# The gate's second product and the decays' one-hot product, with high and low parts stacked on the contraction rows

### What does this kernel compute?

```
# block 1: gate of the gated linear attention, rank 16
g_lr = h @ w_in[:, 8192:8208]                       # (256, 16)
gate_logit = g_lr @ gla_w_gate2 + gla_b_gate        # (256, 1024)
log_a = maximum(log_sigmoid(gate_logit) / 16, -1)
# block 2: decays of the state-space mixer, 16 heads
a_cum = cumsum(dt * a)                              # per chunk and head
lmat = exp(a_cum[l] - a_cum[s])                     # lower triangle only
```

### What was edited?

The operand rows are stacked: high part, low part and again high part of one factor at rows 0, 32 and 64, against high, high and low part of the other. The columns of `glr` are loaded three times, so that its product comes out at the three places (80 rows; the rows between hold neighbouring columns and meet zero rows of `wg2`). Then `gate2` is one fp32r matmul of 80 rows for each 256 columns in place of one in float32. In the decays, `adt2` holds the 16 columns twice, 48 wide, so the high part is at row 0 and the low part at row 32 of `csP`, and one matmul of 48 rows replaces two of 16 rows.

```diff
-    add("glr", w_in, KC, [(8192, 16)], "thin", "h1", chunk=16)
+    add("glr", w_in, KC, [(8192, 32), (8192, 32), (8192, 16)], "thin", "h1", chunk=16)
...
-    ("ma1", 0): ["sg_mix"],
+    ("ma1", 0): ["sg_mix"], ("ma4", 0): ["gate_zero"], ("pa2", 0): ["gate_w"], ("q0", 0): ["gate_g"],
...
         def gate2(i):
...
-            p.wait_ge(s_wg2, 16)
-            p.wait_ge(*evacuated("glr"))
+            p.wait_ge(s_wgp, 1)
+            p.wait_ge(s_glp, 1)
             for j in range(2):
-                t = mm(b[:, 256 * j:256 * j + 256], wg2[0:16, (2 * i + j) * 128:(2 * i + j + 1) * 128], glrT, True, True)
+                t = mm(b[:, 256 * j:256 * j + 256], wg2P[:, (2 * i + j) * 128:(2 * i + j + 1) * 128], glrP, True, True)
...
-            mm(b[0:16, 0:128], adt[:, 0:16], triu, True, True)
-            mm(b[0:16, 128:256], adt[:, 16:32], triu, True, True).then_inc(u.full_sem, 1)
+            mm(b[0:48, 0:128], adt2[:, 0:48], triu, True, True)
+            mm(b[0:48, 128:256], adt2[:, 48:96], triu, True, True).then_inc(u.full_sem, 1)
...
-                    o, l = b[:, 256 * j:256 * j + 256], sel[:, 4 * g + j2 + j, :]
-                    mm(o, l, csh, j == 0, False, share=True)
-                    t = mm(o, l, csl, False, True, share=True)
+                    t = mm(b[:, 256 * j:256 * j + 256], sel[:, 4 * g + j2 + j, :], csP, True, True)
...
+        def gate_w():
+            a.wait_ge(s_wg2, 48)
+            to_v.add(act(wg2P, wg2, ACT.Copy))
+        def gate_g():
+            a.wait_ge(*evacuated("glr"))
+            to_v.add(act(glrP, glrT, ACT.Copy))
...
-            tt(glrT, ps[set_of["glr"]][0][0:16, 0:256], rb[0:16, :], ALU.mult).then_inc(s_accfree[set_of["glr"]], 1)
+            tt(glrT, ps[set_of["glr"]][0][0:80, 0:256], rb[0:80, :], ALU.mult).then_inc(s_accfree[set_of["glr"]], 1)
...
+        def gate_zero():
+            v.wait_ge(s_used, after("ma3"))
+            v.memset(wg2, 0.0).then_inc(s_wgz, 1)
+        def gate_w():
+            heard()
+            lo_part(wg2P[64:80, :], wg2[64:80, :], wg2P[64:80, :]).then_inc(s_wgp, 1)
+        def gate_g():
+            heard()
+            lo_part(glrP[32:48, :], glrT[32:48, :], glrP[32:48, :]).then_inc(s_glp, 1)
...
-            ts(adt, adt, -1.0, ALU.mult).then_inc(s_adt, 1)
+            t = own.add(ts(adt, adt, -1.0, ALU.mult))
+            v.wait_ge(s_x3h, 8)
+            z = own.add(v.memset(adt2, 0.0))
+            v.wait_ge(s_cst, 16)
+            tt(sel1, ident[0:48, 0:16], ident[0:48, 32:48], ALU.add)
+            step(z)
+            step(t)
+            for c in (0, 32):
+                z = v.tensor_copy(v3(adt2, 48)[:, :, c:c + 16], v3(adt, 16))
+            z.then_inc(s_adt, 1)
...
-            lo_part(csl, u.ap[0:16, 0:256], csh).then_inc(u.free_sem, 1)
+            lo_part(csP[32:48, :], u.ap[32:48, 0:256], csP[32:48, :]).then_inc(u.free_sem, 1)
...
-        e.dma_start(wg2, I["gla_w_gate2"][0]).then_inc(s_wg2, 16)
+        e.wait_ge(s_wgz, 1)
+        for r in (0, 32, 64):
+            e.dma_start(wg2[r:r + 16, :], I["gla_w_gate2"][0]).then_inc(s_wg2, 16)
```

More of the change, by code:

```diff
@@ L297, in build @@
     st = tile("st", K0 + 7.75, [128, 256])
-    glrT = tile("glrT", K0 + 8.75, [16, 256])
+    glrT = tile("glrT", K0 + 8.75, [80, 256])
     dg = tile("dg", K0 + 9.75, [128, 256])
+    glrP = tile("glrP", K0 + 9.75, [80, 256], R)
     dtb = tile("dtb", K0 + 10.75, [128, 16])
@@ L332, in build @@
     tmpG = tile("tmpG", G, [128, 2048])
-    wg2 = tile("wg2", G + 8, [16, 1024])
+    wg2 = tile("wg2", G + 8, [80, 1024])
+    wg2P = tile("wg2P", G + 12, [80, 1024], R)
     v_t = tile("v", DD, [128, 2, D])
@@ L393, in build @@
     zs = tile("zs", G, [128, 2, 1024])
-    csh = tile("csh", G + 14, [16, 256], R)
-    csl = tile("csl", G + 15, [16, 256], R)
-    sel = tile("sel", M + 8, [16, 16, 128], R)
+    csP = tile("csP", G + 14, [48, 256], R)
+    adt2 = tile("adt2", G + 15, [128, 96])
+    sel1 = tile("sel1", G + 15.375, [48, 16])
+    sel = tile("sel", M + 8, [48, 16, 128], R)
     ncs, suf = dl1, do1[:, 0:16]
@@ L458, in build @@
     s_x, s_xt = [sem("xin%d" % j) for j in range(5)], [sem("xtok%d" % j) for j in range(4)]
-    s_sgw, s_sgln, s_wg2 = sem("sgw"), sem("sgln"), sem("wg2")
+    s_sgw, s_sgln, s_wg2, s_wgz = sem("sgw"), sem("sgln"), sem("wg2"), sem("wgz")
     s_mem, s_memf, s_x2nd = [sem("mem%d" % tb) for tb in range(2)], [sem("memf%d" % j) for j in range(4)], sem("x2nd")
@@ L463, in build @@
     s_ones, s_xr, s_swt = sem("ones"), sem("xr"), sem("swt")
+    s_wgp, s_glp = sem("wgp"), sem("glp")
     s_h1, s_vsn, s_ya, s_qs, s_ks, s_yb = sem("h1"), sem("vsn"), sem("ya"), sem("qs"), sem("ks"), sem("yb")
@@ L1412, in ssd_sums @@
             full(u)
-            to_v.add(act(csh, u.ap[0:16, 0:256], ACT.Copy))
+            to_v.add(act(csP, u.ap[0:48, 0:256], ACT.Copy))
         def ssd_rows():
             full(use["ssd_cb2"][1])
-            a.wait_ge(s_cst, 16)
-            act(sel, bc(ident[0:16, 0:16].unsqueeze(2), [16, 16, 128]), ACT.Copy).then_inc(s_sel, 1)
+            a.wait_ge(s_adt, 1)
+            act(sel, bc(sel1.unsqueeze(2), [48, 16, 128]), ACT.Copy).then_inc(s_sel, 1)
         def ssd_decays(g):
@@ L1477, in scalar_program @@
             "x_squares1": lambda: x_squares(1), "x_norm": x_norm, "vs0_out": lambda: evac_vs(0, (0, 1)), "sg_norm0": lambda: root("sg0"), "sg_norm1": lambda: root("sg1"),
-            "sg_mix": sg_mix, "gate_log": gate_log, "gate_exp": gate_exp,
+            "sg_mix": sg_mix, "gate_w": gate_w, "gate_log": gate_log, "gate_exp": gate_exp,
             "gate_exp_spans0": lambda: gate_exp_spans(0), "gate_exp_spans4": lambda: gate_exp_spans(4),
@@ L1507, in evac @@
                 evac_ma(i)
+            elif name == "glr":
+                gate_g()
             elif kind == "og":
@@ L2625, in vector_program @@
             "x_squares1": lambda: x_squares(1), "x_norm": x_norm, "x_spread": x_spread, "sg_mask": sg_mask, "sg_norm0": lambda: sg_norm(0),
-            "sg_norm1": lambda: sg_norm(1), "sg_mix": sg_mix, "gate2_0": lambda: gate2(0), "gate2_1": lambda: gate2(1),
+            "sg_norm1": lambda: sg_norm(1), "sg_mix": sg_mix, "gate_zero": gate_zero, "gate_w": gate_w, "gate_g": gate_g, "gate2_0": lambda: gate2(0), "gate2_1": lambda: gate2(1),
             "gate2_2": lambda: gate2(2), "gate2_3": lambda: gate2(3), "gate_log": gate_log, "gate_la": gate_la,
@@ L2806, in pool_program @@
         e.dma_start(dsk, on_all(I["d_skip_2"][0])).then_inc(s_rows, 16)
-        e.wait_ge(s_used, after("ma3"))
-        e.dma_start(wg2, I["gla_w_gate2"][0]).then_inc(s_wg2, 16)
+        e.wait_ge(s_wgz, 1)
+        for r in (0, 32, 64):
+            e.dma_start(wg2[r:r + 16, :], I["gla_w_gate2"][0]).then_inc(s_wg2, 16)
         e.wait_ge(s_used, after("pb1"))
```

### What does the profiler show before the change?

The page is one execution under the profiler, slowest core; times in us unless marked ns, Lnnn a source line. Parts: engine busy times, 40 slices in busy tenths (PEclk is TensorE's granted clock), DMA queues, the critical chain, the costliest instruction groups (busy, mean ns, idle before and its releaser), DMA issues.

```text
span 2086.5 us, 26154 instructions
## 1 busy us (share of the span) xinstructions
PE 2074.2 (99%) x10916; PEld 1772.2 (85%) x10916; DVE 1450.1 (69%) x1717; ACT 957.5 (46%) x940; POOL 12.5 (1%) x27
## 2 busy tenths in 40 slices
PE   9999999999999999999999999999999999999999
PEld 7888888878888888878888888888888888888887
DVE  5776686445566767678888545888854768887676
ACT  6443353244434455465554434445443434444542
POOL 0000000000000000000000000000000000000000
PEclk9999999999999999999999999999999999999999
DMA  9766556445566775545656555655655554554463
GB/s 331 218 186 192 162 174 201 151 161 184 180 188 217 242 258 185 174 149 165 218 182 201 182 192 191 198 186 182 201 189 205 176 178 146 186 174 141 132 238 115
DMA packets 299974, 392.80 MB, mean 188 GB/s; under 512 B 12688, under 2 KB 217536, under 8 KB 298704
## 3 DMA queue, kind: packets, MB, share of 16 engines
q1 hardware_dynamic: 296400, 374.50, 55.3%
q0 software_dynamic: 2736, 14.53, 1.9%
q10 hardware_dynamic: 720, 2.11, 0.3%
HBM read 389.01 MB, written 2.10 MB: 187 GB/s over the span
## 4 chain that ended last, share of the span: by engine, by line
PE 55%; DVE 1%; ACT 0%; issue 0%; DVEq 0%
PE ps L609 53%; PE pm L609 2%; PE pm L612 1%; DVE y L1595 0%; DVE lnt L1595 0%; ACT xt L1060 0%; DVE y L1587 0%; DVE bst L2544 0%; DVE st L2551 0%; DVE xt L1587 0%; DVE xt L1595 0%; DVE st L1595 0%; DVE dg L1591 0%; DVE st L1625 0%; DVE st L1592 0%
## 5 line engine op out<-in xcount | busy, mean ns | idle before, releaser
L1587 DVE TENSOR_TENSOR wl<-raw,wh 128x2048 fp32r<-128x2048 f32 (+2 forms) x364 | 807.4, 2225 | 384.0 <-ACT wh L1060 383.6
L1060 ACT ACTIVATE wh<-raw 128x2048 fp32r<-128x2048 f32 (+2 forms) x364 | 676.0, 1860 | 581.7 <-PE ps L609 558.2
L609 PE MATMUL ps<-xt,wh 128*128 128x512 f32 (+1 forms) x2752 | 668.2, 390 | 0.2 <-ACT wh L1060 0.2
L609 PEld LDWEIGHTS ps<-xt,wh 128*128 128x128 f32 (+1 forms) x2752 | 495.5, 187 | 95.1 <-issue 2.7
L609 PE MATMUL ps<-wh,xt 128*128 128x512 f32 x1664 | 405.0, 392 | 5.2 <-DVE xt L1595 2.1
L609 PEld LDWEIGHTS ps<-xt,wl 128*128 128x128 f32 (+1 forms) x2720 | 359.0, 190 | 20.1 <-DVE wl L1587 0.2
L609 PEld LDWEIGHTS ps<-wh,xt 128*128 128x128 f32 x1664 | 310.1, 188 | 73.0 <-issue 7.2
L609 PE MATMUL ps<-xt,wl 128*128 128x256 f32 (+1 forms) x2720 | 365.7, 282 | 0.0
L609 PE MATMUL ps<-wl,xt 128*128 128x512 f32 x832 | 211.3, 389 | 1.1 <-DVE wl L1587 1.1
L609 PEld LDWEIGHTS ps<-wl,xt 128*128 128x128 f32 x832 | 155.5, 188 | 35.0 <-DVE wl L1587 3.0
L609 PE MATMUL ps<-wh,ach 128*128 128x512 f32 x352 | 137.0, 389 | 0.0
(11 more groups left out here) (322 smaller groups left out, 1303.8 us busy)
## 6 DMA issues: line engine op xcount, KB each, us to landing
raw<-in_w_in SPq DMA_DIRECT2D x146, 1024.0 KB, 5.4
raw<-in_ffn_w_up SPq DMA_DIRECT2D x84, 1024.0 KB, 5.2
raw<-in_ffn_w_down SPq DMA_DIRECT2D x40, 1024.0 KB, 5.0
raw<-in_w_out SPq DMA_DIRECT2D x32, 1024.0 KB, 5.2
raw<-in_w_proj_b SPq DMA_DIRECT2D x16, 1024.0 KB, 5.3
raw<-in_w_proj_a SPq DMA_DIRECT2D x8, 1024.0 KB, 5.4
raw<-in_xa_wk SPq DMA_DIRECT2D x4, 1024.0 KB, 5.2
raw<-in_xa_wq SPq DMA_DIRECT2D x4, 1024.0 KB, 4.9
```

What stands on the lines that cost most here:

```text
L609: return p.matmul(out, l, r, start=start, stop=stop, skip_group_check=share)
L1060: return a.activation(out, in_, func, bias=bias, scale=scale)
L1587: return v.tensor_tensor(out, a, b, op)
```

### How long did it take before?

| | |
|---|---|
| time, median of 3 runs | 2089.84 us (2088.73 to 2090.4) |
| profiled execution, its own time | 2088.33 us |
| span of its profile | 2086.5 us |
| TensorE busy (PE) | 2074.2 us, 99% |
| weight loads (PEld) | 1772.2 us, 85% |
| VectorE busy (DVE) | 1450.1 us, 69% |
| ScalarE busy (ACT) | 957.5 us, 46% |
| mean granted TensorE clock | 0.999 |

### What did the forecast say?

TensorE was taken to bound the kernel; 2.5 us from the gate and 1.9 from the decays, less 0.1 to 0.3 for added loads, net 4.2 off 2089.84, gave 2085.6 us, between 2083.4 and 2088.2 in 8 cases of 10.

### What happened to the run time?

| | before | after |
|---|---|---|
| median of six runs each, taken together | 2090.12 us (2088.73 to 2091.72) | 2082.23 us (2081.28 to 2083.17) |
| profiled execution, its own time | 2088.33 us | 2081.28 us |
| span of its profile | 2086.5 us | 2079.5 us |
| TensorE busy | 2074.2 us | 2068.0 us |
| VectorE, ScalarE busy | 1450.1, 957.5 us | 1453.6, 959.3 us |

What follows compares the result with a forecast made beforehand.

Steps and rivals of the forecast that it cites:

- the premise that TensorE sets the time: Whole kernel: TensorE is busy 99% of the span, so work leaving its stream comes off the end unless something new waits.
- the saving on each of the gate's four groups: Gate's product on TensorE: each group of two matmuls falls from 1.06 to some 0.44 us, 4 x 0.62 = 2.5 us.
- The dip near 1880 us: Clock granted at 0.81 from 1880 to 1889 us, costing 1.7 us; such dips beside all eight groups would give 2099 us.
- The decays' own term: Decays on TensorE: 16 of their 32 matmuls go at 0.12 us each, 1.9 us saved in all.
- The wider unit of glr: Added on TensorE: 48 weight loads of 80 columns in place of 16, put at 0.1 to 0.3 us.
- The new chain through ScalarE and VectorE: After glrT at 241.93 us, copy and subtraction of about 0.4 us each; operand near 242.9, before TensorE asks at 243.25.

### Why was the prediction wrong on the size?

The direction held, and so did the premise that TensorE sets the time: what left its stream came off the end, but for 0.4 us. The measured 7.9 us against 4.2 us forecast come from two terms. **At equal clock the change saves about 5.5 us (2083.16 against 2088.69 us at a mean clock of 0.999, the kernel before timed in a later session), of which the gate gives 3.8 and the decays 1.5, each measured alone; the other 2.4 us of the median are dips of the granted clock, about 1.6 us each, that executions of the changed kernel have fewer of, and the decays' part is what takes them away: with it alone none of ten executions ran at a mean clock of 0.998 or less, which is about two dips or more, with the gate's part alone four of ten.**

- **The failed step: the saving on each of the gate's four groups, put at 0.62 us, measured 1.02.** A group is two matmuls of 256 columns between large ones, and the forecast took one from 1.06 us to 0.44. It kept 0.22 us to open a group and 0.2 us to leave it, read from the spread of the decays, which has 16 rows. For 16 rows that price was right: with the fast type kept but only 16 rows multiplied, a group took 0.43 us. With 80 rows both edges vanish: the first weight load runs 0.2 us ahead of its matmul, under the matmul in front, and the group takes 0.24 us. The old group also cost more than its own 1.06 us, since the large matmuls before and behind the first one took 0.09 and 0.11 us longer. Four groups gave 4.05 us and not 2.5. With 16 rows in the fast type, 1.49 us of it came back; with 80 rows but float32, 2.49 us. So 2.5 us are the float32 type, the sum forecast, and 1.5 us are open weight loads (loads that start only with their matmul), which hang on the count of rows and not on the type.
- The Trainium skill, page "TensorEngine Tiling (Array Packing)", section "Key Properties", says that a change of tiling mode drains TensorE; its section "When to Use Tiling" names row tiling for contractions of at most 64 rows. The traces fit that, but no record names a mode, so this reason is not shown: products of 16 and of 48 rows among those of 128 open with an exposed load, those of 80 rows do not, and the two edges of a 16-row group cost 0.37 to 0.39 us.
- The Trainium skill, page "TensorE: Matmul & The Clock Gate", section "LDWEIGHTS (loading the stationary operand)", says that the time of a load does not depend on its rows. The records agree on the load itself (medians of 184 ns for 16 rows and 192 for 80); what differs is whether it hides.
- **The second failed step: the clock was left out of the sum.** The forecast saw the dip near 1880 us (9 us at a granted 0.81) as a risk and called one dip more or one fewer likely, but gave its sum no term for it. But 30 of 56 timed executions of the kernel before ran at a mean clock of 0.998 or less, and none of 50 of the kernels whose spread was shortened to 16 matmuls or widened to 48 rows. Giving the changed kernel back 32 matmuls of 16 rows returned such executions, 3 of 10, and a dip to 1.2 GHz right behind a spread, in a stretch where TensorE's records leave no gap. So that shape is one cause of the dips; why it is, and why it brought on fewer than before, stays open.
- The decays' own term, 16 of 32 matmuls less, was right: 0.48 us for each of four spreads, 1.9 us. Not forecast was that 0.4 us of it returns, because the last state-space product then waits for VectorE, whose operand was ready only 0.25 us ahead before. Alone, the decays' part gave 1.5 us at equal clock.
- The wider unit of glr cost 0.19 us (0.1 to 0.3 forecast, without a row to read it from). The new chain through ScalarE and VectorE ended at 242.96 us, in time. The forecast of 242.9 is more than its own terms give, 241.93 and twice 0.4 us, or 242.73; `glrT` itself was done 0.13 us later than before.

The range began at 2083.4 us, above the measured 2082.23, for want of both terms. With the gate's four groups at 4.05 us the sum would have given 2084.1 us, still inside the range; the rest hangs on how many of the six executions had a dip, as three took 2081.3 to 2081.4 us at a mean clock of 1.000 and three 2083.1 to 2083.2 us at 0.999.

### What carries over to other kernels?

A small product between large ones is priced by its edges as much as by its columns: look whether its first weight load starts with its matmul or ahead of it, and add what the neighbours lose. Here, a product on 80 rows, 32 of them zero, hid its loads at the price of 0.19 us in the unit that feeds it, while 48 rows hid nothing; no count between was run. Compare executions at equal granted clock before pricing work: with dips of about 1.6 us and gains of 4 to 8, part of the difference of two medians can be the clock's.

### What did the runs show of the hardware?

- A product of 48 rows is no better at its edges than one of 16: a spread of four such matmuls took 0.66 us in both cases.
- The clock fell to its lower level in a stretch where TensorE's records leave no idle time, behind 24 matmuls of 64 columns and a burst of eight matmuls of 16 rows (1863.76 to 1864.94 us with the old shape put back, and near 1882 us in the kernel before). Bursts of four, or of eight with 48 rows, left every one of 15 executions above a mean clock of 0.998. Why is not settled.
- Another dip, near 910 us, comes where TensorE does idle (busy 6.9 us of 9), in three of nine profiles, with either form of the decays; the other six have as much idle time there at a granted clock of 1.00.
